# Turning the gathered token tiles on TensorE instead of VectorE in a mixture-of-experts kernel

## The chip, the core and the metric

The kernel runs on one core of a Trainium2 chip. A core has TensorE (matrix products), VectorE, ScalarE and GpSimd for element work, SyncE and the queues that issue DMAs, a memory SBUF of 128 partitions, and PSUM, into which TensorE writes. The profile names the engines PE, DVE, ACT, POOL and SP. All of the kernel's tensors are f32 except some small bf16 masks. The metric is the device time of one execution in microseconds; less is better.

## The reference

One decoder layer on 1024 tokens of width 1024. A first half mixes tokens (a gated short convolution and a sliding-window attention side by side, from one input projection). The second half, with which the change deals, is a mixture of experts:

```
scores = sigmoid(xn @ w_router)                       # 1024 tokens x 64 experts
# per token: the best 4 of 8 groups by their two best biased scores, in these the best 8 experts
top_w  = 2.5 * scores[chosen] / sum(scores[chosen])
out[t] = x1[t] + swiglu(xn[t], shared) + sum_e top_w[t,e] * swiglu(xn[t], expert e)
swiglu(x, g, u, d) = (silu(x @ g) * (x @ u)) @ d      # 1024 -> 256 -> 1024
```

## The kernel before, in words

The first stage (to about 460 us) goes over eight tiles of 128 tokens: norm, input projection, convolution, attention, output projection, router. It writes the normed tokens `xn` to DRAM (`xn_dram`), and the residual `x1` to `x1_dram`. All engines have their order written out by hand, and wait for each other by semaphores (`s_...`).

Then five of eight tiles go through the shared expert (jobs 0 to `NSH - 1`, with `NSH = 5`), while a table of the routed work is built. Each routed **job** holds 128 rows in two halves of 64 tokens (`HB = 64`): the halves are consecutive blocks of the list of tokens sorted by expert, so half A and half B may belong to different experts. There are 79 jobs with these inputs, and each has the same stages, spread over the engines:

- GpSimd, `gather` (L660): an indirect DMA brings the job's 128 rows of `xn_dram` into `xg[par]` (two buffers, by the parity of the job). The first four are issued by `first_gather`. It may overwrite a buffer when `s_xT_ready` says that the job two before it has been turned. Later `scatter` (L677) adds the job's result rows to DRAM, one indirect DMA for each half (L689).
- VectorE, `turn_x` (L1609): transposes `xg[par]` (tokens on partitions) to `xT[par]` (features on partitions), with 16 block transposes, each of 32 partitions x 256 elements.
- TensorE, `gate_up_halves` (L931): 8 x 2 matmuls into `psP[par]`, for half A with the weights in the slot of its expert in `wts`, for half B with the copy `gu_b[par]`. In the trace each is two instructions, and those of the two halves run as a pair: 16 pairs.
- ScalarE `silu` (L1214), then VectorE `h_mul` (L1619, L1624): the hidden tile `hh`.
- TensorE `t_h` (L943, L946): two transposes of `hh` into `psW`; ScalarE `read_h` copies them to `hT`.
- TensorE `down_halves` (L965): 4 x 2 matmuls of the job before, 8 pairs in the trace, into `psW[:, 2:4]`; half B uses the copy `dn_b`. ScalarE `read_y` (L1230, L1238) copies the result to `ysb`.
- Weights: SyncE loads 3 MB for each of the 64 experts into four slots. VectorE `copy_gu` (L1649, L1652) copies half B's gate and up weights to `gu_b[par]`, ScalarE `copy_dn` (L1240, L1246) its down weights to `dn_b`. Both first load the expert's number into a register and wait for the four slots' load counts.

TensorE's order in the loop body, for job `r`, is `gate_up_halves(r)`, `down_halves(r - 1)`, `t_h(r)`; VectorE's is `h_mul(r)`, `turn_x(r + 2)`, `copy_gu(r + 2)`. `routed_jobs` (L354) runs the body in a hardware loop of four jobs a pass, then a branch for two more and one for one more. With 79 jobs TensorE's loop and branches hold 77, and `last_jobs` two. Three last tiles of the shared expert follow (`gate_up_late` and so on), and then the sums that write the output. `psT` (2 of 8 PSUM banks) is used in the first stage only. A group of eight 128x128 transposes into it is found there three times for each tile (L741, L810, L826).

Of the kernel before, what the change touches and what calls it, by code (L numbers as in the profile page):

```python
# [20 lines left out]
P = 128  # L21
# [13 lines left out]
def hymba_moe(nc, x, mix_norm_w, w_in, conv_w, q_norm_w, k_norm_w, sinks, conv_out_norm_w, attn_out_norm_w,  # L35
# [20 lines left out]
    QUAD = 32  # L56
# [15 lines left out]
    with ExitStack() as ctx:  # L72
# [207 lines left out]
        s_sc_tab = sem("sc_tab")  # L280
        s_gu = sem("gu")
# [255 lines left out]
        def _(pool):  # L537
# [122 lines left out]
            def gather(j, par, copies):  # L660

                pool.wait_ge(s_xT_ready, j - (NSH + 1))
# [7 lines left out]
            def first_gather(r):  # L670
                if r >= 2:
                    pool.wait_ge(s_xT_ready, r - 1)
# [58 lines left out]
        def _(pe):  # L731
# [153 lines left out]

            def gate_up_late(t, ks):
# [159 lines left out]
            down(3)  # L1046

            def jobs(i, ks):
                for k in ks:
# [4 lines left out]
                    down_halves(r + NSH - 1, (was % NSLOT) * SLOTW)  # L1054
                    t_h(r + NSH, psW[:, 0, :])
# [31 lines left out]
        def _(act):  # L1087
# [152 lines left out]
            def copy_dn(r):  # L1240
                e = act.value_load(ringB_i[0:1, bass.ds(r, 1)], min_val=1, max_val=NE)
                act.wait_ge(s_down, r + NSH)
                for sl in range(NSLOT):
                    loads = (e + (NSLOT - sl)) // NSLOT
                    act.wait_ge(dn_ld[sl], (loads + (1 >> loads)) * 16)
                A(dn_b, wts[:, bass.ds((e % NSLOT) * SLOTW + 2 * GUW, FT * D)], ACT.Copy).then_inc(s_dn_copy, 1)  # L1246

# [32 lines left out]
            copy_dn(0)  # L1280
# [3 lines left out]
            copy_dn(1)  # L1284

            def jobs(i, ks):
                for k in ks:
# [4 lines left out]
                    copy_dn(i * 2 + (2 + k))  # L1292
# [15 lines left out]
        def _(dve):  # L1308
# [300 lines left out]
            def turn_x(j, par, nth):  # L1609
                dve.wait_ge(g_ld[par], nth * 16)  # L1610
                dve.wait_ge(s_gu, j - 1)
                for a in range(P // QUAD):
                    rows = xg[a * QUAD:(a + 1) * QUAD, par, :].rearrange("t (k p) -> t k p", k=KT)
                    for q in range(P // QUAD):
                        i = V.transpose(xT[par][q * QUAD:(q + 1) * QUAD, :, a * QUAD:(a + 1) * QUAD],  # L1615
                                        rows[:, :, q * QUAD:(q + 1) * QUAD])
                i.then_inc(s_xT_ready, 1)
# [26 lines left out]
            def loaded_gu(e):  # L1644
                for sl in range(NSLOT):
                    loads = (e + (NSLOT - sl)) // NSLOT
                    dve.wait_ge(gu_ld[sl], (loads + (1 >> loads)) * 32)

            def copy_gu(r, par):  # L1649
                e = dve.value_load(ringB_i[0:1, bass.ds(r, 1)], min_val=1, max_val=NE)  # L1650
                loaded_gu(e)
                V.tensor_copy(gu_b[par].rearrange("p m k f -> p m (k f)"),  # L1652
                              wts[:, bass.ds((e % NSLOT) * SLOTW, 2 * GUW)].rearrange("p (m n) -> p m n", m=2)) \
                 .then_inc(s_gu_copy, 1)

# [87 lines left out]
            turn_x(NSH, 0, 1)  # L1743
            read_shared(3, side(3))
            turn_x(NSH + 1, 1, 1)
# [76 lines left out]
```

## Time and profile before

| | |
|---|---|
| median of 3 runs | 1437.38 us (1436.12 to 1437.68) |
| profiled execution | 1437.38 us, its span 1435.5 us |
| mean granted TensorE clock | 0.995 of full speed |
| instructions | 23858 |
| busy: PE, DVE, ACT, POOL | 1403.0, 1011.6, 442.1, 621.7 us |
| chain that ended last | PE 92%, DMA 4%, DVE 2% |

The span runs from the first to the last instruction of one execution taken by the profiler. A busy share is an average over stages with different limits, and the matmuls' ends are modelled, so their starts are the safer reading. "Issue" is time in which an engine waited for nothing that the profile shows. In the rows below, `bias` is the memory in which `xT` lies, `area` that of `xg`, `ysb`, `gu_b` and `hT`, `dsq` that of `hh`.

### The profile page before, as it was taken

To read this page: it belongs to the slowest core of one execution; us is meant where nothing else is said; L and a number is where in the kernel's file an instruction comes from. 1 tells how busy PE (TensorE), PEld (TensorE's weight loads), DVE (VectorE), ACT (ScalarE), POOL (GpSimd) and SP (SyncE) were. 2 spreads that over 40 slices of the span, in tenths; PEclk is the share of its full clock that TensorE was granted. 3 is DMA by queue.
4 is the path that set the end of the run, shared out by engine and by line. 5 is a ranking of instruction groups with operands and counts; after the bars stand their busy time and mean duration, and the time that the engine had idled before them with its cause. 6 is when DMAs were issued, how large, how long until landed. Compare 5 with 4: busy or idle time off the path is not lost.

```text
span 1435.5 us, 23858 instructions
## 1 busy us (share of the span) xinstructions
PE 1403.0 (98%) x6055; PEld 585.2 (41%) x6056; DVE 1011.6 (70%) x1998; ACT 442.1 (31%) x648; POOL 621.7 (43%) x626
## 2 busy tenths in 40 slices
PE   7999999999999979999999999999999999999997
PEld 3456465565565433333333333333333333333333
DVE  2344454544444569899898899898899899899932
ACT  1223333233234212333333333333333333333330
POOL 3010312302212424556556656655656655655631
PEclk9999999999999989999999999999999999999999
DMA  9511102112019438989899989888999999998927
GB/s 345 188 65 56 54 28 81 45 38 81 30 68 364 162 103 317 310 287 362 286 366 344 314 286 341 249 266 268 316 338 380 327 322 299 314 330 271 348 38 208
DMA packets 74638, 330.07 MB, mean 230 GB/s; under 512 B 14647, under 2 KB 16184, under 8 KB 48932
## 3 DMA queue, kind: packets, MB, share of 16 engines
q1 hardware_dynamic: 45140, 249.62, 45.6%
q0 software_dynamic: 29456, 79.93, 22.7%
q8 instruction: 22, 0.36, 0.1%
q14 instruction: 20, 0.16, 0.0%
HBM read 282.74 MB, written 65.11 MB: 242 GB/s over the span
## 4 chain that ended last, share of the span: by engine, by line
PE 92%; DMA 4%; DVE 2%; issue 1%; SPq 0%; ACT 0%; DVEq 0%; POOLq 0%; POOL 0%; ACTq 0%
PE psP L733 57%; PE psW L733 31%; PE psW L946 2%; DMA area<-x_dram 2%; DMA wts<-in_w_in_dram 1%; PE psW L784 1%; DMA x_dram<-area,sidx 1%; PE psT L826 1%; PE psT L810 1%; DMA wts<-in_w_exp_up_dram 0%; DVE bias L1615 0%; PE psT L741 0%; PE psW L761 0%; DVE area L1422 0%; DVE st_s L1432 0%
## 5 line engine op out<-in xcount | busy, mean ns | idle before, releaser
L733 PE MATMUL psP<-wts,bias 128*64 (+1 forms) x1296 | 576.0, 597 | 11.7 <-DVE bias L1615 8.9
L733 PE MATMUL psP<-area,bias 128*64 128x512 f32 x1264 | 561.4, 597 | 0.0
L1615 DVE STREAM_TRANSPOSE bias<-area 32x256 f32<-32x256 f32 x1264 | 549.4, 435 | 16.3
L733 PE MATMUL psW<-wts,area 128*64 (+2 forms) x1592 | 426.3, 592 | 2.1 <-ACT wts L1246 1.6
L733 PEld LDWEIGHTS psP<-wts,bias 128*64 128x64 f32 (+1 forms) x1296 | 172.9, 138 | 348.1 <-issue 348.1
L733 PE MATMUL psP<-wts,area 128*128 128x512 f32 (+1 forms) x704 | 287.7, 560 | 5.9 <-DMA wts<-in_w_in_dram 4.4
L733 PEld LDWEIGHTS psW<-wts,area 128*64 128x64 f32 (+1 forms) x1592 | 150.7, 147 | 250.3 <-issue 248.5
L689 POOL DMA_INDIRECT out_dram<-area,sidx x79 | 115.7, 1464 | 259.3 <-ACT area L1238 207.2
L689 POOL DMA_INDIRECT x_dram<-area,sidx x79 | 197.3, 2498 | 28.2 <-issue 25.0
L1652 DVE COPY area<-wts 128x4096 f32 x79 | 182.3, 2308 | 16.3 <-issue 14.9
L733 PEld LDWEIGHTS psP<-wts,area 128*128 128x128 f32 x704 | 131.1, 191 | 135.9 <-issue 126.5
L663 POOL COPY gidx<-area 128x1 int32 x75 | 173.3, 2310 | 9.8 <-DVE bias L1615 9.8
L1246 ACT ACTIVATE wts<-wts 128x2048 f32 x79 | 150.9, 1910 | 76.5 <-issue 75.5
L733 PEld LDWEIGHTS psP<-area,bias 128*64 128x64 f32 x1264 | 167.2, 137 | 0.0
L1238 ACT ACTIVATE area<-psW 128x1024 f32<-128x1024 f32 x79 | 80.9, 1024 | 252.9 <-PE psW L733 204.6
L1218 ACT ACTIVATE dsq<-psP 128x256 f32<-128x256 f32 x87 | 33.4, 384 | 293.5 <-PE psP L733 293.5
L666 POOL DMA_INDIRECT area<-xn_dram,gidx x75 | 80.2, 1070 | 69.7 <-POOL gidx L663 63.8
L1624 DVE SCALAR_TENSOR_TENSOR dsq<-dsq,area,psP 128x256 f32<-128x256 f32 x79 | 53.2, 674 | 60.4 <-ACT dsq L1218 59.5
L552 POOL TENSOR_TENSOR st_y<-st_y,minus_half 128x1 f32<-128x1 f32 x16 | 8.9, 557 | 182.3 <-DVE st_y L1313 182.3
L619 POOL DMA_INDIRECT slot_table<-pay,slot_i x64 | 62.6, 978 | 20.3 <-issue 19.1
L552 POOL TENSOR_TENSOR st_q<-st_q,minus_half 128x10 f32<-128x10 f32 x8 | 15.7, 1968 | 107.7 <-DVE st_q L1313 107.7
L1115 ACT ACTIVATE area<-psP,st_x 128x512 f32<-128x512 f32 x32 | 21.8, 683 | 103.0 <-PE psP L733 97.0
(223 smaller groups left out, 805.5 us busy)
## 6 DMA issues: line engine op xcount, KB each, us to landing
wts<-in_w_exp_gate_dram SPq DMA_DIRECT2D x64, 1024.0 KB
wts<-in_w_exp_up_dram SPq DMA_DIRECT2D x64, 1024.0 KB
wts<-in_w_exp_down_dram SPq DMA_DIRECT2D x64, 1024.0 KB
wts<-in_w_in_dram SPq DMA_DIRECT2D x4, 2048.0 KB, 17.5
area<-in_x_dram SPq DMA_DIRECT2D x8, 512.0 KB
wts<-in_w_out_dram SPq DMA_DIRECT2D x1, 4096.0 KB, 19.5
area<-u_dram SPq DMA_DIRECT2D x16, 256.0 KB, 2.8
xn_dram<-area POOLq DMA_DIRECT2D x8, 512.0 KB
```

What stands on the lines that cost most here:

```text
L619: pool.indirect_dma_start(out=table[:, :], out_offset=bass.IndirectOffsetOnAxis(ap=slot_i[:, n:n + 1], axis=0), in_=pay[:, t, j, :], in_of ...
L663: nc.gpsimd.tensor_copy(gidx[:, par:par + 1], tab_i[:, bass.ds(j - NSH, 1)]).then_inc(s_idx_cp, 1)
L666: pool.indirect_dma_start(out=xg[:, par], out_offset=None, in_=xn_dram[:, :], in_offset=bass.IndirectOffsetOnAxis(ap=gidx[:, par:par + 1], ...
L689: pool.indirect_dma_start(out=(out2, x1_dram)[b][:, :], out_offset=bass.IndirectOffsetOnAxis(ap=sidx[b][:, par:par + 1], axis=0), in_=ysb[ ...
L733: return nc.tensor.matmul(out_, lhsT, rhs, start=start, stop=stop)
L946: i = nc.tensor.transpose(to[:, f * P:(f + 1) * P], hh[:, f * P:(f + 1) * P], ident[:, :])
L1218: A(sg, psP[:, par, 0:FE], ACT.Silu).then_inc(s_silu, 1)
L1238: A(ysb[:, par], psW[:, 2:4, :].rearrange("p a n -> p (a n)"), ACT.Copy).then_inc(s_y_ready, 1)
L1246: A(dn_b, wts[:, bass.ds((e % NSLOT) * SLOTW + 2 * GUW, FT * D)], ACT.Copy).then_inc(s_dn_copy, 1)
L1615: i = V.transpose(xT[par][q * QUAD:(q + 1) * QUAD, :, a * QUAD:(a + 1) * QUAD], rows[:, :, q * QUAD:(q + 1) * QUAD])
L1624: V.scalar_tensor_tensor(out=hh.rearrange("t (f p) -> t p f", f=FT), in0=sg.rearrange("t (p f) -> t p f", f=FT), scalar=w, in1=psP[:, par, ...
L1652: V.tensor_copy(gu_b[par].rearrange("p m k f -> p m (k f)"), wts[:, bass.ds((e % NSLOT) * SLOTW, 2 * GUW)].rearrange("p (m n) -> p m n", m ...
```

## The change

`turn_x` is removed. TensorE gets `t_job`: eight transposes of `xg[par]` against the identity into `psT`, issued between `down_halves` and `t_h` for the job two ahead, and twice ahead of the loop. VectorE gets `read_xT`: one copy of `psT` to `xT[par]`. `copy_dn` moves from ScalarE to VectorE, between `h_mul` and `read_xT`. The gathers wait for a new semaphore `s_xg_t`, which `t_job` raises, and `t_job` waits until `psT` has been read for the job before.

```diff
@@ -53,7 +53,6 @@
     FT = FE // P
     assert NT == 8 and KT == 8 and NKV == 2 and DC == DA == 512 and FT == 2
     HB = P // 2
-    QUAD = 32
     JMAX = S * TOPK // P + NE // 2
     JT = JMAX + 6
     MIN_JOBS = S * TOPK // P
@@ -278,6 +277,7 @@
         s_tab_t = sem("tab_t")
         s_tab = sem("tab")
         s_sc_tab = sem("sc_tab")
+        s_xg_t = sem("xg_t")
         s_gu = sem("gu")
         s_silu = sem("silu")
         s_h_ready = sem("h_ready")
@@ -659,7 +659,7 @@
 
             def gather(j, par, copies):
 
-                pool.wait_ge(s_xT_ready, j - (NSH + 1))
+                pool.wait_ge(s_xg_t, j - (NSH + 1))
                 nc.gpsimd.tensor_copy(gidx[:, par:par + 1], tab_i[:, bass.ds(j - NSH, 1)]).then_inc(s_idx_cp, 1)
                 pool.wait_ge(s_idx_cp, copies + 1)
                 carry(pool)
@@ -669,7 +669,7 @@
 
             def first_gather(r):
                 if r >= 2:
-                    pool.wait_ge(s_xT_ready, r - 1)
+                    pool.wait_ge(s_xg_t, r - 1)
                 pool.indirect_dma_start(out=xg[:, r % 2], out_offset=None, in_=xn_dram[:, :],
                                         in_offset=bass.IndirectOffsetOnAxis(ap=tab_i[:, r:r + 1], axis=0),
                                         bounds_check=S - 1, oob_is_err=False).then_inc(g_ld[r % 2], 16)
@@ -883,6 +883,15 @@
                     t_x(NN)
                 out_project(T, 1)
 
+            def t_job(j, par, nth):
+
+                pe.wait_ge(g_ld[par], nth * 16)
+                if not (isinstance(j, int) and j == NSH):
+                    pe.wait_ge(s_xT_ready, j - NSH)
+                for k in range(KT):
+                    i = nc.tensor.transpose(psT[:, k, :], xg[:, par, k * P:(k + 1) * P], ident[:, :])
+                i.then_inc(s_xg_t, 1)
+
             def gate_up_late(t, ks):
                 buf, ld = shared_place(NSH + t)
                 if 0 in ks:
@@ -1044,6 +1053,8 @@
             down(2)
             t_h(4, psP[:, side(4), :])
             down(3)
+            t_job(NSH, 0, 1)
+            t_job(NSH + 1, 1, 1)
 
             def jobs(i, ks):
                 for k in ks:
@@ -1052,6 +1063,7 @@
                     now = pe.value_load(ring_i[0:1, bass.ds(r + 1, 1)], min_val=1, max_val=NE)
                     gate_up_halves(r + NSH, k, (now % NSLOT) * SLOTW)
                     down_halves(r + NSH - 1, (was % NSLOT) * SLOTW)
+                    t_job(r + NSH + 2, k, i + 2)
                     t_h(r + NSH, psW[:, 0, :])
 
             one = routed_jobs(pe, 1, jobs, counts)
@@ -1237,14 +1249,6 @@
                     act.wait_ge(s_added[1], (j - (NSH + 1)) * 16)
                 A(ysb[:, par], psW[:, 2:4, :].rearrange("p a n -> p (a n)"), ACT.Copy).then_inc(s_y_ready, 1)
 
-            def copy_dn(r):
-                e = act.value_load(ringB_i[0:1, bass.ds(r, 1)], min_val=1, max_val=NE)
-                act.wait_ge(s_down, r + NSH)
-                for sl in range(NSLOT):
-                    loads = (e + (NSLOT - sl)) // NSLOT
-                    act.wait_ge(dn_ld[sl], (loads + (1 >> loads)) * 16)
-                A(dn_b, wts[:, bass.ds((e % NSLOT) * SLOTW + 2 * GUW, FT * D)], ACT.Copy).then_inc(s_dn_copy, 1)
-
             x1_square(TB)
             exps(TL, False)
             read_xn(TB)
@@ -1277,11 +1281,9 @@
 
             silu(NSH, 0)
             read_h(NSH)
-            copy_dn(0)
             silu(NSH + 1, 1)
             read_y(NSH, 0, True)
             read_h(NSH + 1)
-            copy_dn(1)
 
             def jobs(i, ks):
                 for k in ks:
@@ -1289,7 +1291,6 @@
                     silu(j, k)
                     read_y(j - 1, 1 - k, False)
                     read_h(j)
-                    copy_dn(i * 2 + (2 + k))
 
             one = routed_jobs(act, 1, jobs)
             with act.If_ne(one, 0):
@@ -1606,15 +1607,10 @@
             conv_gate(tiles[0])
             y_conv_rms(tiles[0])
 
-            def turn_x(j, par, nth):
-                dve.wait_ge(g_ld[par], nth * 16)
+            def read_xT(j, par):
+                dve.wait_ge(s_xg_t, j - (NSH - 1))
                 dve.wait_ge(s_gu, j - 1)
-                for a in range(P // QUAD):
-                    rows = xg[a * QUAD:(a + 1) * QUAD, par, :].rearrange("t (k p) -> t k p", k=KT)
-                    for q in range(P // QUAD):
-                        i = V.transpose(xT[par][q * QUAD:(q + 1) * QUAD, :, a * QUAD:(a + 1) * QUAD],
-                                        rows[:, :, q * QUAD:(q + 1) * QUAD])
-                i.then_inc(s_xT_ready, 1)
+                V.tensor_copy(xT[par], psT[:, :, :]).then_inc(s_xT_ready, 1)
 
             def h_mul(j, par, w):
 
@@ -1641,17 +1637,23 @@
                 b = shared_bank(j)
                 V.tensor_copy(ysb[:, par], psW[:, b:b + 2, :].rearrange("p a n -> p (a n)")).then_inc(s_y_ready, 1)
 
-            def loaded_gu(e):
+            def loaded(ld, e, n):
                 for sl in range(NSLOT):
                     loads = (e + (NSLOT - sl)) // NSLOT
-                    dve.wait_ge(gu_ld[sl], (loads + (1 >> loads)) * 32)
+                    dve.wait_ge(ld[sl], (loads + (1 >> loads)) * n)
 
             def copy_gu(r, par):
                 e = dve.value_load(ringB_i[0:1, bass.ds(r, 1)], min_val=1, max_val=NE)
-                loaded_gu(e)
+                loaded(gu_ld, e, 32)
                 V.tensor_copy(gu_b[par].rearrange("p m k f -> p m (k f)"),
                               wts[:, bass.ds((e % NSLOT) * SLOTW, 2 * GUW)].rearrange("p (m n) -> p m n", m=2)) \
                  .then_inc(s_gu_copy, 1)
+
+            def copy_dn(r):
+                e = dve.value_load(ringB_i[0:1, bass.ds(r, 1)], min_val=1, max_val=NE)
+                dve.wait_ge(s_down, r + NSH)
+                loaded(dn_ld, e, 16)
+                V.tensor_copy(dn_b, wts[:, bass.ds((e % NSLOT) * SLOTW + 2 * GUW, FT * D)]).then_inc(s_dn_copy, 1)
 
             x1_add(TB)
             xn_rms(TB)
@@ -1740,24 +1742,27 @@
             dve.wait_ge(s_gu, 3)
             dve.wait_ge(s_xnT_st, 16 * NT)
             copy_gu(0, 0)
-            turn_x(NSH, 0, 1)
+            read_xT(NSH, 0)
             read_shared(3, side(3))
-            turn_x(NSH + 1, 1, 1)
+            read_xT(NSH + 1, 1)
             dve.wait_ge(s_xn_st, 16 * NT)
             copy_gu(1, 1)
             h_mul(NSH, 0, tab_w[:, 0:1])
             read_shared(NSH - 1, side(NSH - 1))
-            turn_x(NSH + 2, 0, 2)
+            read_xT(NSH + 2, 0)
+            copy_dn(0)
             copy_gu(2, 0)
             h_mul(NSH + 1, 1, tab_w[:, 1:2])
-            turn_x(NSH + 3, 1, 2)
+            read_xT(NSH + 3, 1)
+            copy_dn(1)
             copy_gu(3, 1)
 
             def jobs(i, ks):
                 for k in ks:
                     r = i * 2 + (2 + k)
                     h_mul(r + NSH, k, tab_w[:, bass.ds(r, 1)])
-                    turn_x(r + (NSH + 2), k, i + 3)
+                    copy_dn(r)
+                    read_xT(r + (NSH + 2), k)
                     copy_gu(r + 2, k)
 
             one = routed_jobs(dve, 2, jobs)
@@ -1766,6 +1771,7 @@
             def last_jobs(par):
                 for m in range(2):
                     h_mul(less_2 + (NSH + m), (par + m) % 2, tab_w[:, bass.ds(less_2 + m, 1)])
+                    copy_dn(less_2 + m)
 
             with dve.If_ne(one, 0):
                 last_jobs(1)
```

## Rows read from the trace of the kernel before

**Rows 1.** The page: engines' shares of the chain that ended last.
```profile
PE 92%; DMA 4%; DVE 2%; issue 1%; SPq 0%; ACT 0%; DVEq 0%; POOLq 0%; POOL 0%; ACTq 0%
```

**Rows 2.** Windows view: us, each engine's busy time (x instructions), granted clock, DMA share, GB/s.
```profile
524.00:525.00 1.00, 0.00 (x0) 0.00 (x0) 0.97 (x3) 0.00 (x0) 0.00 (x0) 0.52 0.01 4
560.00:1360.00 800.00, 799.06 (x3696) 264.45 (x3694) 722.98 (x1333) 266.37 (x297) 472.58 (x445) 1.00 0.94 316
```

**Rows 3.** Timeline of one job: start us, length us, engine, line, what, [idle before].
```profile
899.66 7.16 DVE L1615 STREAM_TRANSPOSE bias<-area 32x256 f32<-32x256 f32 x16
...
902.30 0.64 PE L733 MATMUL psP<-wts,bias 128*64 x1
...
906.98 2.29 DVE L1652 COPY area<-wts 128x4096 f32 x1 [0.16 <-issue]
...
909.22 3.60 PE L733 MATMUL psW<-wts,area 128*64 x16
...
910.15 0.67 DVE L1624 SCALAR_TENSOR_TENSOR dsq<-dsq,area,psP 128x256 f32<-128x256 f32 x1 [0.88 <-ACT dsq L1218]
910.43 1.06 POOL L666 DMA_INDIRECT area<-xn_dram,gidx  x1 [0.89 <-POOL gidx L663]
...
912.75 0.44 PE L946 MATMUL psW<-ident,dsq 128*128 128x128 f32 x2
...
913.12 0.64 PE L733 MATMUL psP<-wts,bias 128*64 x1
```

**Rows 4.** Timeline: the hidden tile's transposes at the loop's start and end.
```profile
542.67 0.44 PE L946 MATMUL psW<-ident,dsq 128*128 128x128 f32 x2
...
577.33 0.44 PE L946 MATMUL psW<-ident,dsq 128*128 128x128 f32 x2
...
1356.37 0.44 PE L946 MATMUL psW<-ident,dsq 128*128 128x128 f32 x2
...
1368.20 0.44 PE L946 MATMUL psW<-ident,dsq 128*128 128x128 f32 x2
...
1379.42 0.44 PE L946 MATMUL psW<-ident,dsq 128*128 128x128 f32 x2
...
1387.53 0.67 DVE L1624 SCALAR_TENSOR_TENSOR dsq<-dsq,area,psP 128x256 f32<-128x256 f32 x1 [10.12 <-ACT dsq L1218]
...
1390.24 0.44 PE L946 MATMUL psW<-ident,dsq 128*128 128x128 f32 x2
```

**Rows 5.** Timeline of eight transposes in the first stage.
```profile
80.62 1.04 PE L810 MATMUL psT<-ident,area 128*128 128x128 f32 x8
81.49 1.89 PE L733 MATMUL psP<-wts,area 128*128 128x256 f32 x8
```

**Rows 6.** Timeline of the entry into the loop.
```profile
517.73 1.23 DVE L1642 COPY area<-psW 128x1024 f32<-128x1024 f32 x1 [2.48 <-PE psW L733]
...
520.42 2.29 DVE L1652 COPY area<-wts 128x4096 f32 x1 [1.46 <-issue]
...
522.63 0.87 DVE L1615 STREAM_TRANSPOSE bias<-area 32x256 f32<-32x256 f32 x2
...
530.22 1.11 PE L733 MATMUL psP<-wts,bias 128*64 x1 [8.87 <-DVE bias L1615]
...
539.13 3.60 PE L733 MATMUL psW<-wts,area 128*64 x16
```

**Rows 7.** Chain of waits at the entry: DVEq is VectorE's sequencer.
```profile
517.82 0.55 DVEq L1650
```

**Rows 8.** Timeline of the stall at the loop's start.
```profile
553.34 0.65 DVE L1624 SCALAR_TENSOR_TENSOR dsq<-dsq,area,psP 128x256 f32<-128x256 f32 x1
...
556.06 0.64 PE L733 MATMUL psP<-wts,bias 128*64 x1 [1.58 <-issue]
```

**Rows 9.** Timeline of the last jobs.
```profile
1394.86 3.65 PE L733 MATMUL psW<-wts,area 128*64 x16 [1.60 <-ACT wts L1246]
...
1398.70 1.02 ACT L1238 ACTIVATE area<-psW 128x1024 f32<-128x1024 f32 x1 [4.05 <-DMA x_dram<-area,sidx]
```

## The prediction

> **What bounds the kernel now.** I read the page first: 92% of the chain that ended last is TensorE's [rows 1]. Over the loop of routed jobs TensorE is busy for 799 of 800 us, VectorE for 723, ACT for 266 [rows 2]. A busy share that high can still hide waits, so the next view is the timeline of one job in the middle [rows 3]. There the reader is to see a closed cycle. Sixteen pairs of gate/up matmuls start at 902.30, eight pairs of down matmuls at 909.22, the two transposes of the hidden tile at 912.75, and the next job's first pair at 913.12: 10.82 us, of which 24 pairs at 0.43 us (6.92 / 16) make 10.3. The third view is the row of those two transposes over the whole loop: from 577.33 to 1356.37 there are 72 periods, and (1356.37 - 577.33) / 72 = 10.82 us exactly [rows 4]. So no job in the steady loop waits for anything, and whatever is added to TensorE's stream there is paid in full.
>
> Is VectorE a second bound close behind? Per job it has 7.16 us of block transposes, 2.29 of the weight copy and 0.67 of the product, 10.1 of 10.82 us [rows 3]. But at the loop's end the trace makes the experiment for me: after the last weight copy VectorE sits idle for 10.12 us until the last product, and that job's period is 1390.24 - 1379.42 = 10.82 us all the same [rows 4]. VectorE neither sets the period nor slows the matmuls. DMA has a share of 0.94 in the loop [rows 2], but the even period shows that no load arrives late there, and a longer period only gives loads more time.
>
> **Part by part.** (1) *Added on TensorE*: `t_job`, eight 128x128 f32 transposes for each job, 79 jobs: two calls ahead of the loop, and 77 inside it (the last two jobs have none). The price of one is not its duration but the spacing in a row of them: eight start at 80.62 and the next group at 81.49, so eight cost 0.87 us, 0.109 us each, while the row's 1.04 us make one of them 1.04 - 7 x 0.109 = 0.28 us long [rows 5]. 77 x 0.87 = 67.0 us. Bounds: the two `t_h` transposes leave 10.82 - 10.3 - 2 x 0.109 = 0.3 us per job at the seams; if the new group used up all of that, 0.57 us per job, 44 us in sum, would be the least; each at its full 0.28 us would be 2.24 us per job, 172 us in sum. I take 0.87, since the existing `t_h` pair fits the small spacing (two cost 0.37 us with the seam), and it is the same operation on the same type. The Trainium skill (TensorE: Matmul & The Clock Gate, Part 4, PE-mode transpose) puts a transpose at about 275 ns in a kernel's context and says the result must be copied out of PSUM; the trace agrees with 275 ns as a duration, but starts the next one after 109 ns. By the page's figure as a cost, the sum would be 77 x 8 x 0.275 = 169 us instead of 67.
>
> (2) *The waits of `t_job`.* It sits after the down matmuls and ahead of `t_h`, and waits for the gather and for `read_xT` of the job before. Queued behind it are `t_h` and the next job's matmuls. In the steady loop both waits are long met: the gather issued at 910.43 [rows 3] is the one for the job after next, and its data are first asked for at the end of the following job, some 11 us on. The gather's own release moves from VectorE's last block transpose to TensorE's transpose, which comes earlier; POOL reaches it after the same scatter. `read_xT` comes one job before it is asked for.
>
> (3) *Removed on VectorE*: 16 block transposes, 7.16 us per job. *Added*: `read_xT`, a copy of 128x1024 f32 from PSUM, 1.23 us by L1642 [rows 6], and `copy_dn`, half the elements of the 2.29 us weight copy, so between 1.15 and 2.29; I take 1.2. VectorE falls to 0.67 + 1.2 + 1.23 + 2.29 = 5.4 us per job. What can be late is their order: `copy_dn` waits for the end of down, `read_xT` for `t_job` after it, then `copy_gu`, and only then `h_mul`. Ahead of such a weight copy VectorE's own queue spends 2.6 us on register work (517.82 to 520.42 [rows 6, 7]). Counted from the end of down as 0, with nothing overlapped: 2.6 + 1.2 + 1.23 + 2.6 + 2.29 = 9.9 us, and `h_mul` would end at 10.6. Its input is ready at 0.87 + 0.37 + 6.92 + 0.93 = 9.1 (0.93 is the distance from 909.22 to 910.15 in [rows 3]), and the next gate/up is due at 0.87 + 0.37 + 11.69 = 12.9. By part 4 `h_mul` has to end 2.07 us before that, at 10.9, so even the unoverlapped order fits; with `copy_dn` at 2.29 it would end at 11.7 and cost 0.8 us per job, 65 us in sum. With the register work overlapped (the value load stands ahead of the wait) VectorE is free at about 7. So I take nothing, and 65 us as the upper bound. *Removed on ACT*: a copy per job on an engine that is busy for a third of the loop [rows 2], so nothing.
>
> (4) *TensorE's own queue.* At the start of the loop `h_mul` ends at 553.99 and the next gate/up matmul starts at 556.06, 2.07 us later, 1.58 of them idle in "issue" [rows 8]: after the wait in `t_h` the queue still has register loads to do. In the steady job the product ends at 910.82 and the next gate/up starts at 913.12, 2.30 us later [rows 3], so this work is just covered by queued matmuls. Transposes between down and `t_h` lengthen the cover to 3.2 us, if the queue holds them. That gives gains at both ends of the loop. At the loop's exit two gaps are 1.01 and 0.40 us longer than the usual one (periods 11.83 and 11.22 [rows 4]); 0.87 of the first and all of the second are covered: -1.3 us. The stall at 554 is part of three periods that take 577.33 - 542.67 = 34.66 us, 2.2 more than 3 x 10.82 [rows 4, 8]; it goes as well, because VectorE gets to `copy_gu(2)` without a 7 us turn ahead of it: -2.2 us.
>
> (5) *Loop entry.* TensorE goes idle at 521.35 and starts its first routed matmul 8.87 us later, at 530.22, released by VectorE's turn of 522.63 [rows 6]. After: `t_job(5)` runs at about 521.4, if its gather has landed (it had before VectorE's turn at 522.63); VectorE finishes `copy_gu(0)` at 522.7, `read_xT` at 524.0; `t_job(6)` until 524.9; and the queue's 2.07 us from 524.0 give a first matmul at 526.1: -4.1 us. If the queue's entry into the loop takes 1 us more, -3.1. TensorE's granted clock is at half, 1.2 GHz, from 524 on, after 2.7 idle us, and the first pair takes 1.11 us instead of 0.64 [rows 2, 6]. The 16 pairs from 530.22 to `down` take 8.9 us instead of 6.92, so 2 us are gained too if shorter gaps keep the clock up. I leave that out of the sum and in the range.
>
> (6) *Tail.* TensorE waits 1.60 us for ACT's last `copy_dn` at 1394.86. That goes, but is worth nothing: the last `read_y` at 1398.70 waits for the scatter before it, not for the down matmuls, which end at about 1398.3 [rows 9].
>
> Sum against the profiled execution's 1437.4 us, which is the median too: 1437.4 + 67.0 - 4.1 - 2.2 - 1.3 = 1496.8 us.
>
> **Rivals.** *A: no overlap between transposes.* Price 2.24 us per job: 1437.4 + 172 - 7.6 = 1602 us. For it: the row's duration. Against: the starts 109 ns apart. 4%. *B: the queue or VectorE's new order is exposed.* If few instructions fit in TensorE's queue, the wait of `t_h` is reached only when transposes are draining. At worst all of the 1.58 us idle of [rows 8] returns in each job: +122, 1619 us; VectorE's bound gives +65, 1562. It decides once the cover falls under 2.07 us. Against it: the cover is there today, and grows. The Trainium skill (TensorE: Matmul & The Clock Gate, Part 2, back-to-back issue gap) speaks of a 64-deep window, by which 16 more instructions fit and nothing is exposed; no row here shows the depth. 16%, mostly near the low end. *C: cheaper transposes*, which fill the seams: 0.57 us per job, 1437.4 + 44 - 7.6 = 1474 us. 7%. *D, the other side: the matmuls are slowed today by VectorE's block transposes* and by its traffic to SBUF, and run faster without them. It decides against a slowdown when the pairs come down from 0.43 to 0.40 us (59 / (24 x 79) = 0.031 less); at 0.39 it gives 1497 - 24 x 0.04 x 79 = 1421 us. Against it stands the job of 10.82 us with VectorE idle [rows 4]. 2%. *E: the change moves nothing*, because transposes run beside the down matmuls, which fill only half of the columns each: 1437.4 - 7.6 = 1430 us. Against it: the two halves already run as a pair, and `t_h` adds its 0.37. 1%.
>
> **Numbers.** My forecast has 70%, A 4, B 16, C 7, D 2, E 1. Predicted 1497. The likeliest case's own range is 1491 (clock kept, entry quick) to 1502. The range is to leave out no more than 2 in 10: down to 1486, part of the way to C, and up to 1522, which takes in the milder part of B. A change within 0.2% (2.9 us) is no change that can be told here: faster 0.02, same 0.01, slower 0.97.
>
> **What would show it.** In the trace after: a period of 11.69 us between `t_h` groups, even from job to job, with ten transposes at 0.109 us between down and gate/up; no idle in "issue" ahead of the gate/up matmuls; VectorE at about half of each job; the first routed matmul at about 526. I am wrong if the period has gaps after the transposes (B), if pairs are nearer than 0.43 (D), or if the eight take much less or more than 0.87 (C, A).

## The result: slower by 3.9%, 1494 us

The changed kernel took 1494.05 us (median of 4 runs, 1491.36 to 1494.46), the kernel before 1437.53 in the same comparison: a ratio of 1.0385, with a 95% interval from 1.0371 to 1.0400. Predicted were 1497 us, from 1486 to 1522.

The profiled execution of the changed kernel has a span of 1490.5 us. On its page the chain that ended last has a new member, the transposes into `psT`, with 5% of the span; it answers to [rows 1].

```profile
PE 94%; DMA 3%; DVE 1%; issue 1%; ACT 0%; SPq 0%; DVEq 0%; POOL 0%; POOLq 0%; ACTq 0%
PE psP L733 55%; PE psW L733 30%; PE psT L892 5%; DMA area<-x_dram 1%; DMA wts<-in_w_in_dram 1%; PE psW L955 1%; PE psW L784 1%; PE psT L826 0%; PE psT L810 0%; PE psT L741 0%; DMA out_dram<-area,sidx 0%; PE psW L761 0%; DMA x_dram<-area,sidx 0%; DVE area L1423 0%; DVE st_s L1433 0%
```

The windows view answers to [rows 2]. Of the 800 us TensorE is still busy for all, VectorE for 365 instead of 723, ACT for 123 instead of 266. So half of VectorE's and more than half of ACT's work is gone, and the kernel is slower. In the first line the granted clock is 1.00, where before it was 0.52.

```profile
524.00:525.00 1.00, 0.68 (x6) 0.71 (x7) 1.00 (x2) 0.00 (x0) 0.31 (x1) 1.00 0.21 86
560.00:1360.00 800.00, 800.00 (x3972) 303.76 (x3972) 364.96 (x275) 123.30 (x206) 477.21 (x412) 1.00 0.90 291
```

One job of the loop (L892 is `t_job`, L955 `t_h`, L1656 `copy_dn`, L1613 `read_xT`, L1648 `copy_gu`, L1620 `h_mul`) answers to [rows 3]:

```profile
934.50 1.09 PE L892 MATMUL psT<-ident,area 128*128 128x128 f32 x8
...
935.43 0.38 PE L955 MATMUL psW<-ident,dsq 128*128 128x128 f32 x2
...
935.74 0.64 PE L733 MATMUL psP<-wts,bias 128*64 x1
...
936.40 1.23 DVE L1656 COPY wts<-wts 128x2048 f32 x1 [3.83 <-issue]
...
937.54 1.22 DVE L1613 COPY bias<-psT 128x1024 f32<-128x1024 f32 x1
...
939.02 2.29 DVE L1648 COPY area<-wts 128x4096 f32 x1 [0.26 <-issue]
...
942.66 3.60 PE L733 MATMUL psW<-wts,area 128*64 x16
...
943.41 0.68 DVE L1620 SCALAR_TENSOR_TENSOR dsq<-dsq,area,psP 128x256 f32<-128x256 f32 x1 [2.09 <-ACT dsq L1230]
...
947.12 0.38 PE L955 MATMUL psW<-ident,dsq 128*128 128x128 f32 x2
```

Down ends, eight transposes run from 934.50, two more follow at 935.43, and gate/up starts at 935.74, without idle time between them. VectorE waits for down, copies three times and is free at 941.3, 2.1 us before the product starts at 943.41. The reader is to see that everything on VectorE lies beside TensorE's matmuls, and the eight transposes do not.

The transposes of the hidden tile at the loop's two ends, against [rows 4]:

```profile
537.85 0.38 PE L955 MATMUL psW<-ident,dsq 128*128 128x128 f32 x2
...
1414.85 0.38 PE L955 MATMUL psW<-ident,dsq 128*128 128x128 f32 x2
...
1426.71 0.38 PE L955 MATMUL psW<-ident,dsq 128*128 128x128 f32 x2
...
1437.47 0.44 PE L955 MATMUL psW<-ident,dsq 128*128 128x128 f32 x2
...
1448.29 0.44 PE L955 MATMUL psW<-ident,dsq 128*128 128x128 f32 x2
```

From 537.85 to 1414.85 are 75 periods: 11.693 us each, where the steady period before was 10.82. The difference is 0.873 us per job. The next two periods, at the loop's exit, are 11.86 and 10.76, where before they were 11.83 and 11.22; the last is 10.82 in both.

### The profile page after: what moved, and what is told of

It reads as the page before. It is cut to its first block, busy times and chain, and to the rows that moved or that the text cites. A ratio compares the mean times of both kernels' runs of the same rounds, so it can differ in the third digit from the quotient of the medians.

```text
span 1490.5 us, 24090 instructions
## 1 busy us (share of the span) xinstructions
PE 1470.0 (99%) x6687; PEld 652.1 (44%) x6688; DVE 660.9 (44%) x892; ACT 299.4 (20%) x568; POOL 663.8 (45%) x626
## 4 chain that ended last, share of the span: by engine, by line
PE 94%; DMA 3%; DVE 1%; issue 1%; ACT 0%; SPq 0%; DVEq 0%; POOL 0%; POOLq 0%; ACTq 0%
PE psP L733 55%; PE psW L733 30%; PE psT L892 5%; DMA area<-x_dram 1%; DMA wts<-in_w_in_dram 1%; PE psW L955 1%; PE psW L784 1%; PE psT L826 0%; PE psT L810 0%; PE psT L741 0%; DMA out_dram<-area,sidx 0%; PE psW L761 0%; DMA x_dram<-area,sidx 0%; DVE area L1423 0%; DVE st_s L1433 0%
## 5 line engine op out<-in xcount | busy, mean ns | idle before, releaser
L689 POOL DMA_INDIRECT out_dram<-area,sidx x79 | 173.0, 2190 | 286.9 <-ACT area L1250 215.5
L689 POOL DMA_INDIRECT x_dram<-area,sidx x79 | 247.0, 3127 | 26.6 <-issue 24.0
L1656 DVE COPY wts<-wts 128x2048 f32 x79 | 97.0, 1228 | 298.6 <-issue 298.6
L1648 DVE COPY area<-wts 128x4096 f32 x79 | 181.5, 2297 | 25.2 <-issue 20.7
L1620 DVE SCALAR_TENSOR_TENSOR dsq<-dsq,area,psP 128x256 f32<-128x256 f32 x79 | 53.4, 676 | 178.5 <-ACT dsq L1230 178.5
L1613 DVE COPY bias<-psT 128x1024 f32<-128x1024 f32 x79 | 96.2, 1218 | 3.5 <-PE psT L892 3.4
L892 PEld LDWEIGHTS psT<-ident,area 128*128 128x128 f32 x632 | 67.9, 141 | 65.0 <-issue 65.0
L892 PE MATMUL psT<-ident,area 128*128 128x128 f32 x632 | 86.3, 280 | 1.8 <-DVE bias L1613 1.8
```

Of the source, the lines that this page charges most:

```text
L689: pool.indirect_dma_start(out=(out2, x1_dram)[b][:, :], out_offset=bass.IndirectOffsetOnAxis(ap=sidx[b][:, par:par + 1], axis=0), in_=ysb[ ...
L892: i = nc.tensor.transpose(psT[:, k, :], xg[:, par, k * P:(k + 1) * P], ident[:, :])
L1613: V.tensor_copy(xT[par], psT[:, :, :]).then_inc(s_xT_ready, 1)
L1620: V.scalar_tensor_tensor(out=hh.rearrange("t (f p) -> t p f", f=FT), in0=sg.rearrange("t (p f) -> t p f", f=FT), scalar=w, in1=psP[:, par, ...
L1648: V.tensor_copy(gu_b[par].rearrange("p m k f -> p m (k f)"), wts[:, bass.ds((e % NSLOT) * SLOTW, 2 * GUW)].rearrange("p (m n) -> p m n", m ...
L1656: V.tensor_copy(dn_b, wts[:, bass.ds((e % NSLOT) * SLOTW + 2 * GUW, FT * D)]).then_inc(s_dn_copy, 1)
```

## The experiments

Each was compared with the kernel before on the same chip. Periods are read from the start of one `t_h` group to the next, as in [rows 4].

**Half of the transposes.**

```diff
-                for k in range(KT):
+                for k in range(0, KT, 2):
                     i = nc.tensor.transpose(psT[:, k, :], xg[:, par, k * P:(k + 1) * P], ident[:, :])
```

> The changed kernel with four of the eight transposes of each job left out (the other four column blocks keep stale data, so the routed part is not computed in full). Theory S, the stream: the cost is 0.109 us of TensorE time for each transpose and nothing else. Then the period falls from 11.69 to 11.69 - 0.435 = 11.26 us and the time from 1494 to 1494 - 77 x 0.435 = about 1460 us. Rival F, a fixed cost: most of the 0.87 us per job is a price of the step itself (its two waits, the seam between two kinds of matmul, the queue). Then the period stays near 11.5 to 11.7 and the time at 1480 to 1494 us.

Measured: 1462.71 us, ratio 1.0177 (1.0160 to 1.0194). The timeline shows the four transposes and a period of 1372.86 - 1361.60 = 11.26 us:

```profile
1361.60 0.27 PE L955 MATMUL psW<-ident,dsq 128*128 128x128 f32 x1
...
1372.37 0.66 PE L892 MATMUL psT<-ident,area 128*128 128x128 f32 x4
1372.86 0.38 PE L955 MATMUL psW<-ident,dsq 128*128 128x128 f32 x2
```

10.82 + 4 x 0.109 = 11.26. The step has no fixed price: its waits, its semaphore and the seams cost nothing that the profile can show. Inside the loop one period alone, the fourth, at the first jump back, was longer (11.54); why only that one is open.

**Twice and three times the transposes.** The same line with the range written out twice, and three times.

> The changed kernel with the eight transposes of each job issued twice. Theory S: period 11.69 + 0.87 = 12.56 us, time 1494 + 77 x 0.87 = about 1561 us. Rival F (fixed cost): hardly above 1494. Rival Q (a short TensorE queue exposes its register work): more than S, since 32 more instructions stand ahead of the wait for the product: if a queue of about 64 entries is filled, idle time appears between the transposes and gate/up, and the period goes above 12.7.

> The changed kernel with the eight transposes of each job issued three times. The doubled version had a period of 12.57 us, as the stream says, but 12.88 at every fourth job, at the jump back of the loop, and it lost 9.8 us at the loop's exit. Theory L (TensorE's queue takes in a limited number of instructions, so that the wait for the product is passed only about 32 instructions ahead of the end, whatever stands in front): the period is 13.44 us, with the same 0.3 us more at every fourth job. Theory C (a longer loop body costs at the jump itself): the extra at the jump grows again, by 0.3 us or more. Theory K (the queue holds some 64): the extra at the jump shrinks, as the cover grows by 0.87 us. Time 1640 to 1655 us.

Measured: 1575.92 us, ratio 1.0966 (1.0948 to 1.0985) for twice, and 1635.03 us, ratio 1.1380 (1.1360 to 1.1401) for three times, just below the 1640 expected. The periods are 12.57 and 13.44 us, 0.87 us more each time, as the stream says. But every fourth one is longer, where the loop jumps back: 12.84 to 12.92 with twice, 13.65 to 13.76 with three times. There the queue's register work shows as idle time ahead of gate/up, here in the kernel with three times:

```profile
579.57 2.84 PE L892 MATMUL psT<-ident,area 128*128 128x128 f32 x24
...
582.88 0.64 PE L733 MATMUL psP<-wts,bias 128*64 x1 [0.26 <-issue]
```

With three times as many transposes 1.74 us more of matmuls stand ahead of the next gate/up than with one group, and a gap appears that the single group does not have. So the cover does not grow with what stands in front. The extra at the jump fell from 0.3 to 0.2 us, where L expected the same, C more, and K that 0.87 us of further cover would take it away.

The rows of TensorE's own sequencer decide between them. L953 is the first register operation of `t_h`, ahead of its wait; its row gives duration in ns (least, median, most) and the start. In the doubled kernel, then in the one with three times:

```profile
572.01 0.67 DVE L1620 SCALAR_TENSOR_TENSOR dsq<-dsq,area,psP 128x256 f32<-128x256 f32 x1 [2.75 <-ACT dsq L1230]
...
574.79 1.97 PE L892 MATMUL psT<-ident,area 128*128 128x128 f32 x16
```

```profile
L953 PEldq ALU_OP  x1: 32/32/32, 574.8 to 574.8; - x1
```

```profile
L953 PEldq ALU_OP  x1: 32/32/32, 580.3 to 580.3; - x1
```

With twice the product ends at 572.68, but the sequencer comes to `t_h` only at 574.8, as the first of the 16 transposes starts. With three times the product ends at 577.46, and it comes there at 580.3, 0.7 us after the first of the 24 has started. In the loop's jobs (one of the changed kernel's apart) 15 matmuls and 15 weight loads ahead of `t_h` have not started at that moment with twice, 17 and 16 with three times, and 18 and 16 in the changed kernel, where it lies 0.4 to 0.8 us before the product's end and costs nothing. So the sequencer gets 30 to 34 instructions ahead of TensorE here and no further, as theory L said. What it has to do behind `t_h` is then covered by the last short transposes alone: 2.2 us with twice and 2.3 with three times, and at the jump it needs 2.4 to 2.6.

The doubled kernel was also idle for 7.14 us in one place, at the exit of the loop, in "issue", and the granted clock was at half after it, up to 1499.6 (periods 22.39 and 11.45, where the single group has 11.86 and 10.76). The second fence is its sequencer's row of the branch there, in ns:

```profile
1486.97 0.38 PE L955 MATMUL psW<-ident,dsq 128*128 128x128 f32 x2
...
1494.49 1.11 PE L733 MATMUL psP<-wts,bias 128*64 x1 [7.14 <-issue]
```

```profile
L365 PEldq COMPARE_BRANCH  x1: 5982/5982/5982, 1485.9 to 1485.9; - x1
```

The branch took 5.98 us; in the other thirteen profiles the same one takes 0.35 to 0.36. With three groups the whole exit cost 14.86 - 13.44 = 1.4 us. The sum for twice: 75 x 0.87 + 18 x 0.31 + 10.5 + 0.7 = 82 us over the changed kernel between the first and the last `t_h`, against 67 expected. Of the 9.8 us by which its period is over 12.57, 5.6 are the branch, 1.4 the exit as with three groups, and some 2.6 the half clock (an estimate: six pairs took 5.17 us from 1494.49 on, where 6 x 0.43 would do). Why that one branch took so long is open.

**The copy of the down weights back on ScalarE.**

```diff
                     read_h(j)
+                    copy_dn(i * 2 + (2 + k))
...
                     h_mul(r + NSH, k, tab_w[:, bass.ds(r, 1)])
-                    copy_dn(r)
                     read_xT(r + (NSH + 2), k)
```

> The changed kernel with the copy of the down weights back on ScalarE; the transposes stay on TensorE. Theory S: the copy is off the path on either engine; period 11.69, time 1494 within 3 us; the last down matmuls wait about 1.6 us again, off the path. Rival V (VectorE's new order is part of the cost): the period falls by 0.1 us or more and the time to 1485 or less.

Measured: 1495.02 us, ratio 1.0403 (1.0386 to 1.0421). Period 11.69. Theory S holds in the loop, V falls. The last down matmuls wait 1.60 us again, but "off the path" was wrong, as the last experiment shows.

**VectorE relieved, nothing added on TensorE.** In the kernel before, for the jobs turned in the loop:

```diff
-                    turn_x(r + (NSH + 2), k, i + 3)
+                    turn_x(r + (NSH + 2), k, i + 3, 1)
```

The last argument is the range of both loops in `turn_x`: one block transpose instead of 4 x 4.

> The kernel before with one instead of 16 block transposes for each job turned inside the loop (most of the gathered tile stays unturned, so the routed part is not computed in full). It takes 6.7 us per job off VectorE and changes nothing else. Theory S: VectorE is not in the cycle, so the period stays 10.82 us and the time 1437.5 within 0.3%, perhaps 1 us less at the loop's exit. Rival D (VectorE's block transposes slow the matmuls, or bound the job): the period falls below 10.8, pairs come nearer than 0.43 us, and the time goes to 1420 us or less.

Measured: 1436.80 us, ratio 0.9997 (0.9988 to 1.0007), period 10.82. VectorE's busy time in the stretch of [rows 2] fell from 723 to 241 us (the third pair of numbers is DVE):

```profile
560.00:1360.00 800.00, 799.05 (x3696) 264.43 (x3694) 241.31 (x225) 266.18 (x297) 333.53 (x445) 1.00 0.95 316
```

Two thirds of VectorE's work in the loop away, and no time gained: rival D falls, and with it the idea that relieving VectorE is worth anything here.

**The copy of the down weights on VectorE, with the block transposes left there.**

```diff
                     h_mul(r + NSH, k, tab_w[:, bass.ds(r, 1)])
+                    copy_dn(r)
                     turn_x(r + (NSH + 2), k, i + 3)
```

ScalarE's calls of `copy_dn` are gone, and VectorE's stand where the change has them.

> The kernel before with one part of the change alone: the copy of the down weights moves from ScalarE to VectorE, ahead of the 16 block transposes, which stay there. VectorE then has 10.1 + 1.2 = 11.3 us per job, and from the end of down to the end of the next product 0.9 + 1.23 + 7.16 + 0.2 + 2.29 + 0.67 = 12.4 us. Theory S (the move of the copy is free only because the block transposes are gone): the product is late, TensorE's queue work of about 2 us shows behind it, the mean period rises to 12 to 13 us and the time to 1530 to 1600 us. Rival: the move is free by itself, 1437 us within 0.3%.

Measured: 1654.67 us, ratio 1.1511 (1.1493 to 1.1528): slower by more than either theory said. Two jobs of it (L1613 is the product, L1654 `copy_dn`, L1604 the block transposes, L1641 `copy_gu`):

```profile
964.91 0.44 PE L946 MATMUL psW<-ident,dsq 128*128 128x128 f32 x2 [2.32 <-DVE dsq L1613]
...
967.20 1.11 PE L733 MATMUL psP<-wts,bias 128*64 x1 [1.86 <-issue]
...
975.62 3.60 PE L733 MATMUL psW<-wts,area 128*64 x16
...
979.15 0.44 PE L946 MATMUL psW<-ident,dsq 128*128 128x128 f32 x2
...
980.96 1.23 DVE L1654 COPY wts<-wts 128x2048 f32 x1 [3.75 <-issue]
...
982.10 7.18 DVE L1604 STREAM_TRANSPOSE bias<-area 32x256 f32<-32x256 f32 x16
...
991.64 0.66 DVE L1613 SCALAR_TENSOR_TENSOR dsq<-dsq,area,psP 128x256 f32<-128x256 f32 x1
...
992.35 0.44 PE L946 MATMUL psW<-ident,dsq 128*128 128x128 f32 x2 [2.32 <-DVE dsq L1613]
```

`copy_dn` starts 1.81 us after `t_h` starts (980.96), where I had 0.9 of register work after down; then 7.18 of transposes and 2.29 of copy, and the product ends at 992.30, 2.3 us after the down matmuls. `t_h` follows at 992.35. At 964.91 the same happened, and the next gate/up came 2.29 us later, its first pairs at the clock's lower level (1.11 us instead of 0.64), so that gate/up took 8.42 us instead of 6.92. The mean of 75 periods is 13.64 us. The period is longer than the 12 to 13 us that theory S expected, by that register work and by the clock. The two parts of the change stand in a fixed order: moving the copy is free only after the block transposes have gone.

**The two turns ahead of the loop alone on TensorE.** In the kernel before, with `t_job` and `read_xT` as in the change:

```diff
             down(3)
+            t_job(NSH, 0, 1)
+            t_job(NSH + 1, 1, 1)
...
-            turn_x(NSH, 0, 1)
+            read_xT(NSH, 0)
             read_shared(3, side(3))
-            turn_x(NSH + 1, 1, 1)
+            read_xT(NSH + 1, 1)
```

> The kernel before, with only the two turns ahead of the loop on TensorE and VectorE's copy (jobs 5 and 6); all jobs in the loop keep VectorE's block transposes, and the copy of the down weights stays on ScalarE. By theory S these two cost TensorE time in which it is idle anyway: the first routed matmul at about 526 instead of 530 (-4 us), at the full clock where it was at half (-2 us); period 10.82 as before. Time 1431 to 1434 us, faster than both kernels. Rival: the entry's gain is given back at the third job, which waits for its weights: 1437 us.

> The version with two turns at the entry on TensorE once more, beside the filled one on the same chip. Expected again 0.2 to 0.45% faster than the kernel before (1432 to 1435 us).

Measured: 1433.38 us, ratio 0.9968 (0.9956 to 0.9980), and on another chip 1429.55 us, ratio 0.9956 (0.9942 to 0.9970). Period 10.82, with the 2.1 us stall of the first periods still there (11.37 and 12.33). In the first of these profiles the first routed matmul came at 527.46 and the granted clock was at half after it (0.50 from 528 to 530), against what I expected; in the second it came at 526.33, at the full clock. The gain of the change at its entry can be had without its cost.

**A third turn there.** `t_job(NSH + 2, 0, 2)` behind the two, and `read_xT(NSH + 2, 0)` instead of the third `turn_x`; the first gathers wait for `s_xg_t`.

> As the kernel with two turns at the entry on TensorE, but with the third one (job 7) there too. TensorE pays 0.87 us more and waits for the third gather ahead of its first routed matmul (0.5 to 1.5 us); in exchange VectorE has no 7 us turn ahead of the third weight copy, and the stall of 2.2 us in the first three periods should go. Theory S: 1430 to 1434 us, equal to the version with two within 1 us. Rival: the stall is the third job's weights arriving late, not VectorE's turn; then it stays, and this version is 1 to 2 us slower than the one with two.

Measured: 1435.67 us, ratio 0.9983 (0.9973 to 0.9993). The stall moved and did not go: the first two periods fell to 10.82 and 11.37 from 11.37 and 12.33, but the fourth, fifth and seventh grew to 11.03, 11.55 and 11.50, so that the first seven take 77.9 us together, against 77.8 with two turns. VectorE now sits idle in these jobs ahead of a weight copy, released by a load (0.51 us), and ahead of two turns, released by gathers (1.59 and 1.67 us). And TensorE waited 2.27 us for the third gather ahead of the loop, with its clock at half when it started:

```profile
528.61 1.97 PE L893 MATMUL psT<-ident,area 128*128 128x128 f32 x8 [2.27 <-DMA area<-xn_dram,area]
530.95 1.11 PE L734 MATMUL psP<-wts,bias 128*64 x1 [0.37 <-issue]
```

The first routed matmul came at 530.95, 3.5 us later than the 527.46 of the version with two. The wait was mis-sized (0.5 to 1.5 us expected). That loads stand close behind VectorE's turn as the stall's cause is argued from those idle times, not shown.

**TensorE kept busy at the entry.** Between the two turns, and after the second:

```diff
+            def fill(n):
+                for _ in range(n):
+                    mm(psP[:, 0, :], ident[:, :], wts[:, 0:512], True, True)
...
             t_job(NSH, 0, 1)
+            fill(2)
             t_job(NSH + 1, 1, 1)
+            fill(1)
```

> The version with two turns at the entry on TensorE, and three idle-time matmuls of 128x512 f32 between them (two after the first turn, one after the second; their results are overwritten unread). In the profile of the version without them the granted clock fell to half near 527 us, and the first four pairs of the first routed job took 0.85 us. If the idle time ahead of them is what lets it fall, the clock stays at 1.0 and the time is 1 to 2 us less: about 1431.5 to 1432.5 us. If not, or if the matmuls delay the first routed one, 1433 to 1434 us.

Measured: 1431.03 us, ratio 0.9961 (0.9947 to 0.9975), beside 0.9956 for the version without them on the same chip. Inconclusive: the clock stayed up at the entry, but so it did in that execution of the other. And here it fell at the third job's stall (0.52 from 550 to 551), and the pairs take 0.85 us up to 553:

```profile
549.83 0.93 PE L734 MATMUL psP<-wts,bias 128*64 x1 [1.52 <-issue]
...
550.55 1.06 PE L734 MATMUL psP<-wts,bias 128*64 x1
```

The period there is 14.11 us instead of 12.32, so 1.8 us were lost at another place, behind idle times of 0.48 and 1.52 us that the other version has too (0.48 and 1.43) at the full clock.

**The changed kernel again.**

> The changed kernel once more, on this chip, beside the others. Expected 1494 us, ratio 1.0385 within its interval. The question is the granted clock at the loop's entry: if it is sometimes at half for a stretch of the first routed job, runs differ by up to 2 us, and this profile may show a slow stretch near 524 to 530 us that the first profile did not.

Measured: 1494.64 us, ratio 1.0391 (1.0377 to 1.0405). This execution does have the slow stretch:

```profile
524.73 1.06 PE L892 MATMUL psT<-ident,area 128*128 128x128 f32 x8 [1.76 <-DVE bias L1613]
526.94 0.77 PE L733 MATMUL psP<-wts,bias 128*64 x1 [1.15 <-issue]
...
527.50 1.06 PE L733 MATMUL psP<-wts,bias 128*64 x1
...
530.83 0.59 PE L733 MATMUL psP<-wts,bias 128*64 x1
```

From 526.94 to 530.83 five pairs take 3.89 us, where 5 x 0.43 = 2.15 would do: 1.7 us lost. In the first profile the idle times ahead of them were the same (1.77 and 1.09 us there, 1.76 and 1.15 here) and the clock stayed up. What tips it is open; it can account for 1.7 of the 3 to 4 us by which executions of the changed kernel on one chip differ.

**The last copy alone on VectorE**, with two turns at the entry on TensorE. ScalarE's loop ends two jobs earlier and its last two are written out, the second without `copy_dn`; VectorE:

```diff
                     h_mul(less_2 + (NSH + m), (par + m) % 2, tab_w[:, bass.ds(less_2 + m, 1)])
+                    if m == 1:
+                        copy_dn(less_2 + m)
```

> The version with two turns at the entry on TensorE, and the last job's copy of the down weights alone on VectorE, which is idle there; all other copies stay on ScalarE. In all profiles whose last copy is ScalarE's, the last result is read 8.45 or 8.46 us after the last transposes of the hidden tile start, in all with VectorE's copy 7.07 or 7.08, and the loads behind it start 1.6 to 1.9 us earlier. Theory: that is the copy, not the transposes; then this version shows 7.07 too, and the time is 1.4 to 1.9 us below the one with two turns: 1428 to 1431 us, a ratio of about 0.995. Rival: the last result waits for the scatter before it (the step as the prediction put it), and the shift has another cause; then 8.46 stays.

Measured: 1430.68 us, ratio 0.9948 (0.9934 to 0.9961), the lowest ratio of all; its interval overlaps with that of the version without this step, so the total alone does not tell them apart. The timeline does:

```profile
1388.36 0.44 PE L956 MATMUL psW<-ident,dsq 128*128 128x128 f32 x2
...
1390.17 1.23 DVE L1691 COPY wts<-wts 128x2048 f32 x1 [3.94 <-issue]
...
1391.61 3.65 PE L734 MATMUL psW<-wts,area 128*64 x16 [0.24 <-DVE wts L1691]
...
1395.44 1.02 ACT L1250 ACTIVATE area<-psW 128x1024 f32<-128x1024 f32 x1 [5.52 <-DMA out_dram<-area,sidx]
```

The last result is read 1395.44 - 1388.36 = 7.08 us after the last `t_h`, with 1.23 us of copy on an engine that was free, and a wait of 0.24 instead of 1.60 us ahead of down. It is the copy, not the transposes.

## Why the prediction was right, and where it was not

1. *The bound.* TensorE's stream sets the period: right. VectorE idle did not help (the relieved kernel, 0.9997), and half, once, twice and three times the transposes gave 11.26, 11.69, 12.57 and 13.44 us.

2. *The price of a transpose.* 0.87 us for eight was forecast from [rows 5], 0.873 measured. The largest term, 67.0 us, is right to 0.3 us. Rivals A, C and E fall with it. One sum in its bounds was off: the pairs fill 6.92 + 3.53 = 10.45 us of a period, not 10.3, so the seams hold 0.15 us and C's price was 0.72, not 0.57; nothing hung on it. By the Trainium skill's 275 ns, given there for a bf16 transpose in one kernel (TensorE: Matmul & The Clock Gate, Part 4, PE-mode transpose), taken as a cost it would have been 1599 us. Here a row of eight is 1.09 us long and holds the next group off by 0.93, so a length of 275 ns is not a price.

3. *VectorE's order.* It was forecast to be free at about 7 us after down; it is free at 941.31, 6.8 us after 934.50. The upper bound of 65 us was not needed. That the order can cost a great deal, the kernel with `copy_dn` beside the block transposes shows: 1654.67 - 1438.34 = 216 us more than the kernel before.

4. *TensorE's queue.* Rival B did not come with one group of transposes: from the product's end to the next gate/up are 947.43 - 944.09 = 3.3 us, where a cover of 3.2 was forecast. Forecast for the exit were gaps of 0.14 and 0; measured 11.86 - 11.69 = 0.17, and 10.76 is under 10.82. The stall at the loop's start is gone: its three periods are 11.70, 11.69 and 11.69. That VectorE's missing turn alone did this is not shown, as the version with a third turn at the entry moved the stall to later jobs; here the period is also 0.87 us longer, which gives loads time. And "if the queue holds them" has the limit that the doubled and tripled kernels show, 30 to 34 instructions. The Trainium skill (TensorE: Matmul & The Clock Gate, Part 2, Back-to-back issue gap) speaks of a 64-deep window. The traces do not agree with it as the distance that the sequencer gets ahead: in the doubled kernel 47 instructions are left ahead of `t_h` at the product's end, fewer than 64, and it comes to `t_h` 2 us later.

5. *Entry.* Forecast 526.1 us. The stretch before it ran 0.33 us later in this execution (`down(3)` starts at 518.08 instead of 517.75), so 526.47 - 0.33 = 526.14 us answers to it:

```profile
518.08 3.60 PE L733 MATMUL psW<-wts,area 128*128 128x512 f32 x8
...
520.75 2.29 DVE L1648 COPY area<-wts 128x4096 f32 x1 [1.46 <-issue]
...
521.51 1.04 PE L892 MATMUL psT<-ident,area 128*128 128x128 f32 x8
...
522.96 1.22 DVE L1613 COPY bias<-psT 128x1024 f32<-128x1024 f32 x1
...
524.32 1.06 PE L892 MATMUL psT<-ident,area 128*128 128x128 f32 x8 [1.77 <-DVE bias L1613]
...
526.47 0.64 PE L733 MATMUL psP<-wts,bias 128*64 x1 [1.09 <-issue]
```

The two turns run while VectorE copies, each step at its forecast time within 0.3 us once the 0.33 are taken off. The clock stayed up here (0.43 to 0.48 us from pair to pair from the first on), which the sum had left out and the range had kept: 2 us.

6. *Tail: wrong.* The prediction said that the wait for the last `copy_dn` "is worth nothing: the last `read_y` at 1398.70 waits for the scatter before it". The step that failed is this overlap: the read waits for the down matmuls, and they wait for the copy. The changed kernel:

```profile
1450.09 1.23 DVE L1656 COPY wts<-wts 128x2048 f32 x1 [3.84 <-issue]
...
1451.53 3.65 PE L733 MATMUL psW<-wts,area 128*64 x16 [0.23 <-DVE wts L1656]
...
1455.36 1.02 ACT L1250 ACTIVATE area<-psW 128x1024 f32<-128x1024 f32 x1 [5.52 <-DMA out_dram<-area,sidx]
```

The read comes at 1455.36 - 1448.29 = 7.07 us after the last `t_h`, where it was 8.46 [rows 4, 9]: 1.39 us earlier, and the down matmuls start 4.62 - 3.24 = 1.38 us earlier. Both times the read starts 3.8 us after down starts. All seven profiles with ScalarE's last copy show 8.45 or 8.46, all seven with VectorE's 7.07 or 7.08, and in all fourteen the read starts 3.83 or 3.84 us after down does, whatever releaser its row names. The loads of the last stage start 1.6 to 1.8 us earlier. So what I had as slack, 0.4 us between 1398.3 and 1398.70, was none: a matmul's end is modelled, and the read always comes that much behind it.

The terms together, from the profiled executions. The first `t_h` starts at 537.85 instead of 542.67: -4.8, made of the later start (+0.3), one group of transposes (+0.9), the entry (-4.1) and the clock (-2.0: gate/up lasts 533.38 - 526.47 = 6.91 us instead of 8.91). From there to 1426.71 it is +63.3, where the forecast's 76 x 0.87 - 2.2 - 0.9 make 63.0; then -0.5 up to 1448.29, forecast -0.4; and -3.1 in the tail. Of these 1.8 are the last stage's loads, which start that much earlier (1.4 of it the read of point 6, the other 0.4 not explained). The other 1.2 are the time from the first of these loads to the sum that waits for the last, 23.7 instead of 24.9 us (between 22.8 and 25.2 in the profiles, with no order by kernel that I could see). That is 55.0 us between the executions, and 56.5 between the medians, where 59.4 were forecast. The clock at the entry and the tail are the difference. The clock's part is luck of the execution: another one of the changed kernel lost 1.7 us there.

## What to carry to other kernels

Before work is moved from an engine that looks busy to the one that is full, look for the place where the busy one already has nothing to do: if the period stays the same there, relieving it is worth nothing. Price an operation on a pipelined engine by the spacing of its starts, not by its length. And take a change apart by place: the transposes cost 67 us in the loop and gained at its entry, the copy's move gained behind it, and the version that keeps only these two is 0.5% faster than the kernel before.

## What the runs showed that I had not expected

More short instructions on TensorE ahead of a wait did not cover the register work behind it without limit: its sequencer got only 30 to 34 instructions ahead, so that with 16 or 24 transposes a gap of 0.2 to 0.3 us came at each jump of the loop, and none with 8. One branch at the loop's exit took 5.98 us in one kernel, and 0.36 with a longer body of the same form. And the releaser named in a row need not be what decides: the read of the last result was put down to a scatter, and moved by 1.39 us when the matmuls did.
